# Two identity products ahead of the waits for the last weights

### Which function is being tuned?

```
def swiglu(h, w_in, w_out):
    gate, up = jnp.split(h @ w_in, 2, axis=-1)
    return (jax.nn.silu(gate) * up) @ w_out      # w_out: 2816 x 1024
...
x = x + 0.5 * swiglu(rmsnorm(x, ffn2_norm[l]), ffn2_w_in[l], ffn2_w_out[l])
return rmsnorm(x, final_norm)
```

### What does the change do?

Ahead of the first of the 22 units TensorE waits once more for a semaphore of VectorE, which says that the sum over the pair of partitions has been read from bank 3. From the ninth unit on, ahead of the wait for the unit, TensorE runs two products of the identity with itself (128x128, float32) into columns 128 to 255 of that bank, which nothing reads; column 0 is used later. These are 28 products for 14 units.

```
+            w.wait_ge(s_svw, 5)
             o = opened("last")
             for i, t in enumerate(F2_ORDER):
                 if i == 4:
                     turn_hidden(2)
+                if i >= 8:
+                    for _ in range(2):
+                        e.matmul(PB[3][:, 128:256], ident[:, :], ident[:, :], start=True, stop=True)
                 u = fetch("ffn2_out", i)
                 c, at = t % 11 // 4, 128 * (t % 11 % 4) + 64 * (t // 11)
                 w.wait_ge(s_hid2, c + 1)
```

### What does the profiler show before the change?

How to read it: one execution, slowest core, us unless ns; L and a number is a source line. 1 busy time by engine, 2 the same in 40 slices (tenths; PEclk the granted TensorE clock), 3 DMA queues, 4 the chain that set the end, 5 groups by cost and what they waited for, 6 DMA issues and landing times.

```text
span 834.2 us, 12017 instructions; the slowest of 8 cores (830.1 to 834.2 us)
## 1 busy us (share of the span) xinstructions
PE 806.3 (97%) x4669; PEld 589.2 (71%) x4669; DVE 475.5 (57%) x1008; ACT 340.7 (41%) x671; POOL 41.0 (5%) x112
## 2 busy tenths in 40 slices
PE   7999999999999999999999999999999999979986
PEld 6887777777777788888864658999999396323321
DVE  4979999999888675687876882422200143011001
ACT  5476988888787743423223444100011010000100
POOL 2000000301030030000010000000000000000000
PEclk8999999999999999999999999999999999998887
DMA  8341454445534223323999425999999999999994
GB/s 243 98 130 51 104 124 102 126 102 118 109 104 100 88 89 101 101 72 101 326 337 332 149 76 167 332 348 282 293 301 323 290 324 344 321 343 321 331 332 167
DMA packets 49336, 168.95 MB, mean 203 GB/s; under 512 B 5632, under 2 KB 6912, under 8 KB 49280
## 3 DMA queue, kind: packets, MB, share of 16 engines
q1 hardware_dynamic: 46032, 158.81, 59.2%
q0 software_dynamic: 2240, 7.34, 5.4%
q10 hardware_dynamic: 1008, 2.03, 0.8%
HBM read 167.83 MB, written 0.33 MB: 202 GB/s over the span
## 4 chain that ended last, share of the span: by engine, by line
PE 82%; DVE 7%; DMA 6%; ACT 3%; issue 2%; SPq 0%; DVEq 0%
PE pb L1021 14%; PE pb L854 12%; PE pb L855 11%; PE pb L856 11%; PE pb L1029 10%; PE pb L1211 5%; DMA wb<-in_ffn_out 5%; PE pb L965 4%; PE pb L1158 2%; PE pb L1228 2%; PE pb L1100 2%; PE pb L1080 2%; PE pb L1110 1%; DVE CV L1820 1%; DMA H<-in_x 1%
## 5 line engine op out<-in xcount | busy, mean ns | idle before, releaser
L854 PE MATMUL pb<-XR,wr 128*128 128x512 f32 x344 | 141.6, 412 | 0.0
L855 PE MATMUL pb<-XL,wr 128*128 128x512 f32 x344 | 135.1, 393 | 0.0
L856 PE MATMUL pb<-XR,wl 128*128 128x512 f32 x344 | 135.0, 392 | 0.0
L1648 DVE TENSOR_TENSOR wl<-raw,wr 128x1024 fp32r<-128x1024 f32 (+1 forms) x60 | 72.1, 1202 | 25.2 <-ACT wr L1345 25.1
L1345 ACT ACTIVATE wr<-raw 128x1024 fp32r<-128x1024 f32 (+1 forms) x60 | 62.3, 1038 | 58.2 <-PE pb L856 55.6
L854 PEld LDWEIGHTS pb<-XR,wr 128*128 128x128 f32 x344 | 65.1, 189 | 16.5 <-issue 3.6
L1021 PE MATMUL pb<-XW,wb 128*128 128x130 f32 (+1 forms) x640 | 74.1, 275 | 2.4 <-DVE SG L2036 1.6
L856 PEld LDWEIGHTS pb<-XR,wl 128*128 128x128 f32 x344 | 65.0, 189 | 14.4
L1021 PEld LDWEIGHTS pb<-XW,wb 128*128 128x128 f32 x640 | 72.7, 190 | 3.1 <-DVE SG L2036 2.0
L855 PEld LDWEIGHTS pb<-XL,wr 128*128 128x128 f32 x344 | 65.3, 190 | 12.7 <-issue 0.2
L1820 DVE SCALAR_TENSOR_TENSOR CV<-U,vec,CV 128x512 f32<-128x512 f32 x72 | 54.1, 752 | 2.6
(11 more groups left out here) (420 smaller groups left out, 1260.9 us busy)
## 6 DMA issues: line engine op xcount, KB each, us to landing
raw<-in_ssm_in SPq DMA_DIRECT2D x40, 512.0 KB, 3.8
wb<-in_mix_rows SPq DMA_DIRECT2D x26, 512.0 KB, 5.5
wb<-in_ffn_in SPq DMA_DIRECT2D x24, 512.0 KB, 12.4
wb<-in_ffn_out SPq DMA_DIRECT2D x17, 512.0 KB, 15.4
wb<-in_ffn_a SPq DMA_DIRECT2D x17, 512.0 KB, 18.5
DB<-cum POOLq DMA_DIRECT2D x28, 256.0 KB, 5.0
wb<-in_mla_in SPq DMA_DIRECT2D x11, 512.0 KB, 11.0
raw<-in_ssm_out_a SPq DMA_DIRECT2D x8, 512.0 KB, 3.7
```

The source lines that it names most:

```text
L854: e.matmul(o, r, xr, start=first, stop=False)
L855: e.matmul(o, r, xl, start=False, stop=False)
L856: return e.matmul(o, l, xr, start=False, stop=last)
L1648: e.tensor_tensor(wl[j % NS][:, 0:width(j)], raw[j % NR][:, 0:width(j)], wr[j % NS][:, 0:width(j)].bitcast(F32), ALU.subtract).then_inc(s_ ...
```

### What were the times without the change?

| what | value |
|---|---|
| time, median of 3 runs | 835.95 us (835.88 to 836.11) |
| profiled execution, its time | 835.94 us |
| its span on the slowest core (core 5) | 834.2 us |
| spans of cores 0 to 7, us | 832.7, 833.1, 832.5, 833.8, 833.8, 834.2, 830.1, 832.4 |
| mean granted clock of cores 0 to 7 | 0.987, 0.992, 0.973, 0.974, 0.973, 0.974, 0.994, 0.992 |
| TensorE busy, core 5 | 806.3 us (97%) |
| read from memory, core 5 | 167.83 MB, 202 GB/s over the span |

### Did it help?

The kernel now needs 0.92% more time.

| | before | with the change |
|---|---|---|
| time, median | 835.95 us (835.88 to 836.11) | 843.43 us (842.97 to 844.67) |
| ratio, 95% interval | | 1.0092 (1.0072 to 1.0111) |
| span of the slowest core in the profile | 834.2 us (core 5) | 841.3 us (core 2) |
| mean granted clock of cores 0 to 7 in the profile | 0.973 to 0.994 | 0.973 to 0.975 |
| TensorE busy, that core | 806.3 us | 817.9 us |

The kernel became slower by 0.92%, some 7.5 us; 837.4 us was predicted, a change within 0.2%.

What follows compares the result with a forecast made beforehand. It took loads at the full DMA rate to set the pace mid-phase and TensorE the end; about 2.5 us of late pairs less about 0.7 us of slack left 1.8 us, so 837.4 us, range 835.6 to 839.0 us.

Steps and rivals of the forecast that it cites:

- No transfer would move: Last stage: the last transfers stay put, as they were issued some 20 us before they land, ahead of the ninth unit.
- The price of a pair: Fillers on TensorE: each about a 128x128 weight load, 0.19 us at full clock, 0.23 at 0.81; 0.38 to 0.47 a pair.
- The row that the price was taken from: Profile row of another stage's 128x128 weight loads, read as 0.19 us per filler at a full clock.
- The pairs up to the sixteenth unit fit into the waits: Through the sixteenth unit, TensorE's waits for loads hide the pairs, as the 1.42 us ahead of 819.51 us.
- the wait of 1.42 us that was to hide a pair: TensorE's wait ahead of the unit at 819.51 us in the kernel before, the example of spare time for a pair.
- The last six pairs cost 2.5 us, less 0.7 us of slack: Last six units: six pairs add about 2.5 us, hidden slack of about 0.7 takes up part, 1.8 us left on slowest core.
- The fillers would not lift the clock: Last stage: a rise from 0.81 to 1.00 not counted on; a partial rise would take some tenths off.
- The way to a clearly slower end, 839.2 us: End of the stage: no slack, and all pairs of the last seven units come at 0.47 us, giving 839.2 us.

### Why was the prediction wrong?

It forecast 837.4 us, no change, and the kernel took 843.43 us. **The main cause: with two fillers TensorE needs 1.96 us for a unit at its granted clock of 0.81, and the loads bring one every 1.53 us, the last ones some 1.25 us apart.** From the eighth unit on TensorE waits for nothing; 14 steps of 1.96 us end its last product at 835.1 us instead of 827.94, 7.2 us later, which is the lengthening of the slowest core's span (834.2 to 841.3 us).

- **No transfer would move: right.** The DMA share between 810 and 820 us stayed at 1.00, at 344 GB/s against 343. The loads come as before, and TensorE is what is late.
- **The price of a pair, one weight load per product and nothing beside it, 0.38 to 0.47 us: about half of what it costs, and this is the step that failed first.** A pair costs 0.91 us at 0.81 (1.96 us for a unit with it, 1.05 without). With one product per unit the step was 1.69 us, so the second product adds 0.27 us; if the first costs as much, 0.37 us are left for leaving the stream of the unit's own products and taking it up again, a term that the forecast put at nothing. The count was wrong as well: each float32 product of the identity is two records with a weight load each, 56 for the 28 products. The row that the price was taken from counts records too, 640 of them, two for each product of the program. That hurt less, since a record adds some 0.13 us to the step and not the 0.22 us that its load lasts: four records make 0.54 us, where the forecast had up to 0.47 us for two loads. Two transposes, one record each, in place of the products brought the step to 1.62 us, which fits a price by records.
- **The pairs up to the sixteenth unit fit into the waits: wrong.** At 0.81 a step of 1.96 us is over 1.53, the wait of 1.42 us that was to hide a pair is gone, and the sixteenth unit starts at 822.05 us instead of 819.51, 2.5 us late. On cores at 1.00 a step of 1.65 us is over 1.53 too, and with the pairs ahead of units 9 to 16 alone TensorE no longer waited among these units. It cost nothing there (836.81 us, ratio 1.0003 to the kernel before), but only because the six units behind them had no pairs and made up for it.
- **The last six pairs cost 2.5 us, less 0.7 us of slack: the slack was right, the cost was not.** From the start of the sixteenth unit to the end of the last product it took 13.05 us (822.05 to 835.1) instead of 8.43 (819.51 to 827.94), 4.6 us more: six pairs of 0.91 us are 5.5 us, less 0.8 us of slack. With those six pairs alone the kernel took 839.16 us on cores at 1.00 for most of the stage, ratio 1.0045, over 3 us, of which some 1 us came from a fall of the clock.
- **The fillers would not lift the clock: right.** TensorE was busy for 28.73 of 28.74 us, and the clock was 0.81 in all of it. It had been 0.81 from 750 us on, long before the first filler. But its weight in the sum was missed: a pair costs 0.91 us at 0.81 and 0.79 at 1.00, the unit with it 1.96 and 1.65. Where all cores stood at 1.00 from 810 us on, the same kernel took 840.34 us, ratio 1.0044, not 1.0092. In one timed execution of the change the cores at a mean clock of 0.991 to 0.997 had spans of 834.7 to 836.9 us, and those at 0.972 and 0.973 had 839.4 to 842.1 us.
- **The way to a clearly slower end, 839.2 us, was too mild**, because it doubted the slack and kept the price.

What stays open: the eight pairs alone, and the six alone, were timed only at 1.00; at 0.81 only their steps are measured. The split of a pair's price between its records and the break is an estimate from steps with one product and with two. And why part of the cores stand at 0.81 from 750 us on in some runs and none in others was not tried.

### What carries over to other kernels?

Where an engine follows a stream of loads, compare its time per unit, with the addition and at the clock granted there, with the time between loads: 1.05 us against 1.53 was slack, 1.96 us is a new bound, and a pair of products was enough for that. Price an added instruction by a row of the same kind of instruction, counted per instruction of the program: a float32 product may be two records in the trace. Add a term for breaking the stream that it is put into; here that was 0.37 of 0.91 us. Work put ahead of a wait is free only where the wait is longer, or where enough slack follows to take the delay up. Here the last units had some 0.2 us each.

### What did the runs show of the hardware?

- The kernel before shows no cost of the lower clock in this stage: 835.95 us with half of the cores at 0.81 from 750 us on, and 835.76 and 836.34 us in later executions in which every core had a mean clock of 0.987 or more. Its loads set the pace there. The fillers uncovered the clock.
- The clock of 0.81 held through 28.7 us of full work and, in the kernel before, in a stretch with TensorE busy for 6.96 of 10 us; 0.81 is neither of the levels of 1.2 and 2.4 GHz. The Trainium skill, "TensorE: Matmul & The Clock Gate", section "Seeing it yourself", describes a peak-current limit that takes a die to 13/16 of the full clock, 0.8125, while dense work of several cores lasts. The granted clock agrees with the level; that a whole die goes together does not agree with the profile of the kernel before, where from 750 to 780 us cores 0 and 1 had a clock of 1.00 and cores 2 and 3 of the same die 0.81.
- The break between the stream of 128x64 products and one of 128x128, as the estimate from steps with one product and with two has it, hardly scales with the clock: 0.37 us at 0.81; at 1.00 it is 1.43 - 0.86 - 0.22 = 0.35 us, with 0.86 us for a unit and 1.65 - 1.43 = 0.22 us for a product.
- The clock can fall to half for a moment. With pairs ahead of the last six units alone, core 7 waited 2.49 us ahead of 818.71 us, and its next pair and unit then ran at 1.2 GHz (each row has a stretch, its length, the busy time and count of PE, PEld, DVE, ACT and POOL, and then the clock, the DMA share and GB/s):

```profile
816.20:818.70 2.50, 0.01 (x2) 0.00 (x0) 0.00 (x0) 0.00 (x0) 0.00 (x0) 1.00 1.00 321
...
820.90:822.80 1.90, 1.90 (x5) 0.29 (x4) 0.00 (x0) 0.00 (x0) 0.00 (x0) 0.50 0.76 261
```

The unit in it took 1.90 us from its start to the next pair, 1.01 us for those that followed. From the start of the sixteenth unit to that of the last core 7 took 11.44 us, and core 0, which had no such stretch there, 9.91. Core 5 fell in the same way after a wait of 2.31 us, but core 3 waited 2.55 us ahead of 810.73 us and stayed at 1.00, so that the wait alone brings the fall is not shown.
